# Output projection and FFN of a streaming encoder block: split fp32r products replaced by plain f32 products in column tiles

### What is the reference?

```python
        o = jnp.concatenate([y_rwkv, y_mla], axis=-1) @ w_out[l]
        x = x + gate_m * rms_norm(o, g_post_mix[l])

        h = rms_norm(x, g_pre_ffn[l]) * (1.0 + scale_f) + shift_f
        o = conv_ffn(h, w_ffn_up[l], conv_w[l], conv_b[l], w_ffn_down[l])
        x = x + gate_f * rms_norm(o, g_post_ffn[l])
...
def conv_ffn(h, w_ffn_up, conv_w, conv_b, w_ffn_down):
    S = h.shape[1]
    u = h @ w_ffn_up
    up = jnp.pad(u, ((0, 0), (CONV_WIDTH - 1, 0), (0, 0)))
    uc = conv_b + conv_w[CONV_WIDTH - 1] * u
    for j in range(CONV_WIDTH - 1):
        uc = uc + conv_w[j] * up[:, j:j + S]
    gate, val = jnp.split(uc, 2, axis=-1)
    return (jax.nn.gelu(gate, approximate=True) * val) @ w_ffn_down
```

### What does the change do?

Output projection and FFN multiply plain f32 throughout; rounding, remainders, their buffers and their semaphores are gone. The 64 own tokens are a stationary tile of 64 columns: two such tiles, with the same tokens and different weight columns, write the two partition halves of one PSUM bank. The 2 halo tokens are multiplied apart, in stationary tiles of 32 columns (30 of them zero), four side by side over the partitions. Row data (gates, x, u) lie accordingly in 128 partitions x 1024, with the halo rows in tiles of their own; sums of squares over a row are put together by small matmuls. The stream has 16 slots. The order of units is the same. The core of the diff (norms, gates and the layout of host data are left out):

```diff
-SLOTS = 10
+SLOTS = 16
 EARLY_SLOTS = 8
-LATE_FROM = 6
-HSLOTS = 4
...
+def SLOT_OF(n):
+
+    return n % SLOTS
...
-        m["stream"] = [early[:, n, :] for n in range(EARLY_SLOTS)] + [late[:, n, :] for n in range(SLOTS - EARLY_SLOTS)]
+        behind, _ = mem.put("stream_z", [P, 4, SUNIT], F32, mem.z)
+        late, _ = mem.put("stream_late", [P, 2, SUNIT], F32, mem.ring)
+        spare, _ = mem.put("stream_spare", [P, 2, SUNIT], F32, mem.spare)
+        m["stream"] = [early[:, n, :] for n in range(EARLY_SLOTS)] + [behind[:, n, :] for n in range(4)]
+        m["stream"] += [late[:, n, :] for n in range(2)] + [spare[:, n, :] for n in range(2)]
...
-        def remainder(eng, n):
-
-            eng.wait_ge(s["w_hi"], n - KD + 1)
-            eng.tensor_tensor(w_lo(n), m["stream"][SLOT_OF[n]], w_hi[:, n % HSLOTS, :].bitcast(F32),
-                              ALU.subtract).then_inc(s["w_lo_pool" if on_pool(n) else "w_lo_dve"], 1)
...
         def _(sp):
             for n in range(EARLY_SLOTS, UNITS):
-                if stood_before(n) is None:
-
-                    sp.wait_ge(s["gate_m"], NB)
-                    sp.wait_ge(s["gate_f"], NB)
-                else:
-
-                    sp.wait_ge(s["used"], stood_before(n) + 1)
+                if n >= SLOTS:
+                    sp.wait_ge(s["used"], n - SLOTS + 1)
                 load_stream(sp, m, d, n)
...
-            pool.memset(hid[:], 0.0).then_inc(s["zeroed"], 1)
-
-            for n in range(KD, UNITS):
-                if on_pool(n):
-                    remainder(pool, n)
+            pool.memset(yh[:], 0.0).then_inc(s["zeroed"], 1)
+            pool.memset(h2_halo[:], 0.0).then_inc(s["zeroed"], 1)
...
         def _(pe):
-            def use(n, lhs, b0, first, last):
-
-                wait_stream(pe, n)
+            def of_rows(n, lhs, first, last):
+
                 for i in range(NB):
-                    mm = pe.matmul(bank[b0 + i][0:N, :], lhs, m["stream"][SLOT_OF[n]][:, cols(i)], start=first,
-                                   stop=last)
+                    for h in range(2):
+                        mm = pe.matmul(bank[i][HALF[h], :], lhs, stream[SLOT_OF(n)][:, cols(2 * i + h)], start=first,
+                                       stop=last)
+                return mm
+
+            def loaded(n):
+
+                pe.wait_ge(m["stream_loaded"][SLOT_OF(n)], 16 * (n // SLOTS + 1))
...
+            for k in range(KD):
+                loaded(k)
+                of_rows(k, y(k)[:, OWN], k == 0, k == KD - 1)
+                if k == 0:
+                    pe.wait_ge(s["yh"], 2)
+                for j in range(QUADS):
+                    mm = pe.matmul(bank[2][quad(j), :], yh[:, k, :], stream[SLOT_OF(k)][:, cols(j)], start=k == 0,
+                                   stop=k == KD - 1)
                 mm.then_inc(s["used"], 1)
-
-            def use_split(n, parts):
-
-
-                pe.wait_ge(s["w_hi"], n - KD + 1)
-                for b, hi, lo, at, first, last in parts:
-                    pe.matmul(bank[b][0:N, :], hi, w_hi[:, n % HSLOTS, at:at + T], start=first, stop=False)
-                for b, hi, lo, at, first, last in parts:
-                    pe.matmul(bank[b][0:N, :], lo, w_hi[:, n % HSLOTS, at:at + T], start=False, stop=False)
-                wait_lo(pe, n)
-                for b, hi, lo, at, first, last in parts:
-                    mm = pe.matmul(bank[b][0:N, :], hi, w_lo(n)[:, at:at + T], start=False, stop=last)
+                if k == 2:
+                    mod_rows(2 * KD, 4)
+                    mod_rows_halo(2 * KD, 6)
...
+            def up(g, i):
+
+                n = up_unit(g, i)
+                loaded(n)
+                w = stream[SLOT_OF(n)]
+                b, b_halo = (4, 5) if g % 2 == 0 else (2, 3)
+                for x in range(2):
+                    k = 2 * i + x
+                    if g == 0:
+                        pe.wait_ge(s["h2_act" if k // 4 % 2 else "h2"], k // 8 * 4 + k % 4 + 1)
+                    for h in range(2):
+                        pe.matmul(bank[b][HALF[h], :], h2[:, k, :], w[:, cols(2 * x + h)], start=k == 0, stop=k == KD - 1)
+                if g == 0 and i == 0:
+                    pe.wait_ge(s["h2_halo"], 1)
+                for x in range(2):
+                    k = 2 * i + x
+                    for j in range(QUADS):
+                        at_ = 2 * x * T + j * T // 2
+                        mm = pe.matmul(bank[b_halo][quad(j), 0:T // 2], h2_halo[:, k, :], w[:, at_:at_ + T // 2],
+                                       start=k == 0, stop=k == KD - 1)
                 mm.then_inc(s["used"], 1)
 
+            def down(g, i):
+
+                n = down_unit(g, i)
+                loaded(n)
+                of_rows(n, hid[:, g % 2, i, :], g == 0 and i == 0, g == FGROUPS - 1 and i == DNU - 1)\
+                    .then_inc(s["used"], 1)
...
+            def turn(g):
+
+                pe.wait_ge(s["u"], 2 * g + 2)
+                if g:
+                    pe.wait_ge(s["gate_c2"], 4 * g)
+                    pe.wait_ge(s["val_c2"], 4 * g)
+                for x in range(2):
+                    for j in (2 * x, 2 * x + 1):
+                        pe.matmul(tokens(j)[:, :, OWN], u[:, g % 2, j * P:(j + 1) * P],
+                                  con(m, "ident").rearrange("p (b t) -> p b t", b=2), start=True, stop=True)
+                    for y_ in range(2):
+                        of = con(m, "corner", 2 * QUADS).rearrange("p (b x t) -> p x b t", b=2, x=2)[:, x]
+                        mm = pe.matmul(tokens(2 * x + y_)[:, :, 0:HALO], u_halo[:, g % 2, y_ * P:(y_ + 1) * P], of,
+                                       start=True, stop=True)
+                    mm.then_inc(s["uturned"], 1)
+
...
-            def round_weights(n):
-
-                wait_stream(act, n)
-                if n >= KD + HSLOTS:
-                    act.wait_ge(s["used"], n - HSLOTS + 1)
-                act.activation(w_hi[:, n % HSLOTS, :], m["stream"][SLOT_OF[n]], ACT.Copy).then_inc(s["w_hi"], 1)
...
             def keep_rows(g):
 
+                b, b_halo = (4, 5) if g % 2 == 0 else (2, 3)
                 act.wait_ge(s["used"], up_unit(g, UPU - 1) + 1)
-                for b in range(2):
+                if g >= 2:
+                    act.wait_ge(s["uturned"], 2 * (g - 1))
+                act.activation(u[:, g % 2, :], bank[b][:], ACT.Copy).then_inc(s["u"], 1)
+                act.activation(u_halo[:, g % 2, :], bank[b_halo][:, 0:T // 2], ACT.Copy).then_inc(s["u"], 1)
...
+            for g in range(FGROUPS):
+                keep_rows(g)
+                begin_conv(g)
+                gelu(g)
...
+                dve.wait_ge(s["gelu"], g + 1)
+                dve.wait_ge(s["val_c2"], 4 * g + 4)
+                dve.tensor_tensor(hid[:, g % 2], gate[:], val[:], ALU.mult).then_inc(s["hid"], 1)
...
```

More of the change, by code:

```diff
@@ L1632, in stage_ffn @@
     N = NT_OWN
-    NB = D // T
-    names = ("rows", "gate_m", "gate_f", "gain", "vecs", "sq", "ss", "root", "rstd",
[3 rows of a table removed]
-             "hid_hi", "hid_lo")
+    NB = D // T // 2
+    QUADS = D // T
+    names = ("rows", "gate_m", "gate_f", "gain", "vecs", "zeroed", "yh", "sq", "sq_halo", "total", "root", "rstd",
+             "scaled", "x1", "x1_halo", "sq2", "sq2_halo", "total2", "root2", "rstd2", "inv", "turned", "turned_halo",
+             "h2", "h2_act", "h2_scaled", "h2_halo", "used", "u", "uturned",
+             "gate_at", "gate_c1", "gate_c2", "gelu", "val_at", "val_c1", "val_c2", "hid", "sq3",
+             "total3", "root3", "rstd3", "scaled3", "x2")
@@ L1674, in cols, with quad @@
             return slice(i * T, (i + 1) * T)
[L1676 to L1690, removed]
-        def remainder(eng, n):
-            eng.wait_ge(s["w_hi"], n - KD + 1)
-            eng.tensor_tensor(w_lo(n), m["stream"][SLOT_OF[n]], w_hi[:, n % HSLOTS, :].bitcast(F32),
-                              ALU.subtract).then_inc(s["w_lo_pool" if on_pool(n) else "w_lo_dve"], 1)
+        def quad(j):
+            return slice(j * P // QUADS, (j + 1) * P // QUADS)
         def conv(n, f):
@@ L1706, in down_unit, with tokens, halo_columns @@
             return KD + min(g + 2, FGROUPS) * UPU + g * DNU + i
+        def tokens(j):
+            at_ = j % 2 * 2 * N
+            return bank[6 + j // 2][:, at_:at_ + 2 * N].rearrange("p (b t) -> p b t", b=2)
+        def halo_columns(a):
+            return a.rearrange("p (j k) -> p k j", k=4).rearrange("p k (j t) -> p k j t", t=1)\
+                .broadcast_to([P, 4, QUADS, HALO])
         @blk.sync
@@ L1755, in mod_rows @@
[L1755 to L1784, removed]
@@ L1786, in _, with mod_rows @@
-            pe.wait_ge(s["turned"], NB)
+                    for h in range(2):
[4 more added lines that the diff above has]
+                pe.wait_ge(m["stream_loaded"][SLOT_OF(n)], 16 * (n // SLOTS + 1))
+            def mod_rows(c0, b0):
+                for k in range(4):
+                    for j in range(QUADS):
```

(231 more changed lines are left out.)

216 lines of the change are left out of this document (47 added, 169 removed), and 3 rows, old and new, of the table names.

### What does the profiler show before the change?

How to read it: one execution, slowest core, us unless ns; L and a number is a source line. 1 busy time by engine, 2 the same in 40 slices (tenths; PEclk the granted TensorE clock), 3 DMA queues, 4 the chain that set the end, 5 groups by cost and what they waited for, 6 DMA issues and landing times. The chain is left out here.

```text
span 1347.8 us, 22789 instructions; the slowest of 8 cores (1334.5 to 1347.8 us)
## 1 busy us (share of the span) xinstructions
PE 1144.9 (85%) x9870; PEld 725.0 (54%) x9870; DVE 898.7 (67%) x1045; ACT 573.1 (43%) x802; POOL 353.7 (26%) x108
## 2 busy tenths in 40 slices
PE   4467689999989999999679999597779897898976
PEld 1234347777767777777446443354445454454543
DVE  6756746778567787786331410657797878988786
ACT  4211124444424434342222310466566665676654
POOL 0411012122011121112410000144445544455443
PEclk9788889999889999999769999698899989999999
DMA  9899944566454565646439057487889988899870
GB/s 292 293 329 340 342 160 136 197 197 218 158 198 159 204 214 201 204 175 214 148 108 337 0 168 258 184 308 239 291 289 319 307 287 290 294 328 307 291 255 16
DMA packets 47451, 311.82 MB, mean 231 GB/s; under 512 B 5297, under 2 KB 5297, under 8 KB 14897
## 3 DMA queue, kind: packets, MB, share of 16 engines
q1 hardware_dynamic: 46976, 308.22, 67.1%
q10 hardware_dynamic: 375, 2.15, 0.6%
HBM read 309.30 MB, written 1.05 MB: 230 GB/s over the span
## 5 line engine op out<-in xcount | busy, mean ns | idle before, releaser
L763 DVE CUSTOM_DVE_ANT_0 work<-work,vec 128x2048 f32<-128x2048 f32 x96 | 244.8, 2556 | 48.5 <-DMA work<-in_w_mod 48.4
L1695 DVE TENSOR_TENSOR ff_stream_lo<-work,ff_w_hi 128x2048 fp32r<-128x2048 f32 x70 | 237.7, 3430 | 57.6 <-ACT ff_w_hi L1842 57.6
L1695 POOL TENSOR_TENSOR ff_stream_lo<-work,ff_w_hi 128x2048 fp32r<-128x2048 f32 x36 | 180.7, 5020 | 279.7 <-ACT ff_w_hi L1842 279.7
L1842 ACT ACTIVATE ff_w_hi<-work 128x2048 fp32r<-128x2048 f32 x106 | 199.7, 1911 | 68.7 <-PE banks L1752 68.7
L549 POOL TENSOR_TENSOR w_lo<-w_raw,w_hi 128x1024 fp32r<-128x1024 f32 x42 | 105.8, 2523 | 437.8 <-ACT w_hi L569 437.8
L1752 PE MATMUL banks<-ff_stream_lo,ff_h_hi 128*66 128x512 f32 x288 | 85.3, 421 | 58.5 <-DVE ff_stream_lo L1695 57.6
L1084 PE MATMUL banks<-h_hi,w_hi 128*128 128x512 f32 x272 | 118.8, 437 | 3.4 <-DVE z L748 1.7
L1084 PE MATMUL banks<-h_hi,w_lo 128*128 128x512 f32 x272 | 117.9, 434 | 0.0
L1084 PE MATMUL banks<-h_lo,w_hi 128*128 128x512 f32 x272 | 111.9, 412 | 0.0
L1747 PE MATMUL banks<-ff_w_hi,ff_h_hi 128*66 128x512 f32 x352 | 106.2, 428 | 1.5 <-ACT ff_w_hi L1842 1.4
L1749 PE MATMUL banks<-ff_w_hi,ff_h_lo 128*66 128x512 f32 x352 | 102.8, 417 | 0.0
(11 more groups left out here) (277 smaller groups left out, 1941.0 us busy)
## 6 DMA issues: line engine op xcount, KB each, us to landing
work<-in_w_mod SPq DMA_DIRECT2D x96, 1024.0 KB, 7.1
work<-in_w_up SPq DMA_DIRECT2D x72, 1024.0 KB, 7.1
work<-in_w_down SPq DMA_DIRECT2D x34, 1024.0 KB, 7.6
w_raw<-in_w_in SPq DMA_DIRECT2D x42, 512.0 KB, 5.4
stream_late<-in_w_up SPq DMA_DIRECT2D x16, 1024.0 KB, 7.1
piece<-in_pieces SPq DMA_DIRECT2D x16, 896.0 KB, 11.4
work<-in_w_out SPq DMA_DIRECT2D x14, 1024.0 KB, 23.5
stream_late<-in_w_down SPq DMA_DIRECT2D x10, 1024.0 KB, 7.3
```

The lines of the kernel that those rows point to most:

```text
L763: dve.tensor_tensor_reduce(buf[:, u % MSLOTS, :], buf[:, u % MSLOTS, :], silu[:], 1.0, vec(m, "b_mod", c), ALU.mult, ALU.add, accum_out=m[ ...
L1695: eng.tensor_tensor(w_lo(n), m["stream"][SLOT_OF[n]], w_hi[:, n % HSLOTS, :].bitcast(F32), ALU.subtract).then_inc(s["w_lo_pool" if on_pool ...
L1842: act.activation(w_hi[:, n % HSLOTS, :], m["stream"][SLOT_OF[n]], ACT.Copy).then_inc(s["w_hi"], 1)
```

### How long did it take before?

| | before |
|---|---|
| time, median of 3 runs | 1345.69 us (1344.23 to 1346.92) |
| profiled execution, its own time | 1349.58 us |
| span of its slowest core (core 4) | 1347.8 us |
| spans of all eight cores | 1334.5 to 1347.8 us |
| busy: PE, PEld, DVE, ACT, POOL | 1144.9, 725.0, 898.7, 573.1, 353.7 us |
| HBM read | 309.30 MB |

### What was expected?

The prediction took memory to bound the stage: loads from 787 us, 432 to 438 us for 140 units, the last landing near 1222, then about 12 us, sum 1236. It predicted 1238 us, range 1222 to 1278.

### What happened to the run time?

Run time went down by 7.8%.

| | before | changed |
|---|---|---|
| median | 1346.31 us (4 runs) | 1251.96 us (4 runs, 1243.21 to 1370.2) |
| ratio, 95% interval | | 0.9219 [0.917, 0.9267] |
| profiled execution, its own time | 1349.58 us | 1243.68 us |
| span of its slowest core | 1347.8 us (core 4) | 1241.9 us (core 1) |

Two of the four runs of the changed kernel (1260.24 and 1370.2 us) showed a lower granted clock on the cores of one die or of both and count for the median only; the two that are compared with the kernel before took 1243.21 and 1243.68 us.

The account below looks back on a forecast made before the run.

Parts of the forecast that it names:

- the old stage stood close to the memory, not at it: FFN before, 865 to 1302 us: moved only 289 GB/s, DMA share 0.84, against 344 GB/s with the DMA engines full.
- an up unit would cost 2.7 us, a down unit 1.7: TensorE in the FFN: own tokens 4 x 0.43 = 1.7 us a unit; an up unit adds about 1.0 us of halo.
- the memory sets the pace: FFN: a unit takes 3.08 us to load at 340 GB/s; TensorE's eleven groups need 315 us, with turns about 335.
- the last load would land near 1222 us: Weight stream from 787 us: 140 units, 146.8 MB, at 335 to 340 GB/s take 432 to 438 us.
- 12 us behind the last load: End of the kernel: one unit and a final norm with half as many steps, about 12 us against 46 before.
- sixteen slots let the loads run on: Weight stream: with sixteen slots instead of ten, loads run from 787 us without a stop; no separate gain given.
- The strong one: FFN: column tiles don't overlap for 512-column products; FFN 770 us, kernel ends near 1650; slower overall was given 0.04.
- The mild one: FFN up units: 32-column halo tiles overlap only in pairs; up unit 3.5 us, kernel ends near 1280; no own chance given.

### Why was the prediction right?

**What was forecast.** 1238 us, between 1222 and 1278. The two runs of the changed kernel that are compared took 1243.21 and 1243.68 us (ratio 0.9219, interval 0.917 to 0.9267); the median of all four is 1251.96 us.

**Main cause.** Two plain f32 products with 64 stationary columns run side by side on TensorE, at the price of one. A weight unit in plain f32 then costs TensorE 1.79 us (a down unit) or 2.87 us (an up unit, with its halo products), about what the three fp32r products cost (2.76 us). So the split can go, and with it the rounding on ScalarE and the remainders on VectorE and GpSimd; for those of VectorE TensorE had waited 66 us in the FFN's 437 us. The loads no longer stand still for TensorE, and the stage runs at the pace of the memory. The numbers that show it: with the split dropped and the tile of 66 columns kept, a unit cost 3.44 us, and the kernel gained only 0.5% (1340.9 us, ratio 0.9955), though TensorE no longer waited. Plain f32 in column tiles with ten slots brought the ratio to 0.9401, and sixteen slots to 0.9219. With the tiles kept but all of the FFN's own products sent to one half, four products took 3.57 us instead of 1.87 and the kernel 1448.95 us (one run). Neither split products in column tiles nor sixteen slots with the 66-column tile were tried; that the slots would gain nothing in the latter is argued, not shown (TensorE was busy there without a pause from 1000 to 1100 us).

**Step: the old stage stood close to the memory, not at it.** Right. It moved 289 GB/s in the FFN; the new one moves 335 GB/s from 785 to 1231 us with the DMA engines busy 0.99 of the time.

**Step: an up unit would cost 2.7 us, a down unit 1.7.** The overlap is right, a term is missing: 2.87 and 1.79 us. The forecast priced the own products at 0.43 us for each two instructions, and that is what they cost: with the halo products left out, four up units in a row took 6.87 us, 1.72 us each. What it put at nothing is the change of tile form: beside halo products the same four products took 1.87 us, 0.15 us more. The halo's sixteen instructions took 1.00 us and eight of them 0.57 us, so a quarter-wide instruction costs 0.43 / 8 = 0.054 us and the change back about 0.14 us. The forecast's 1.0 us for the halo hit this, but it stood there without working; four side by side at 0.43 / 2 us would have given 0.86 us. The Trainium skill, "TensorEngine Tiling (Array Packing)", Overview, gives up to 2 times for tiles of at most 64 and up to 4 times for at most 32. The trace agrees with these as bounds, changes of form included: 3.57 / 1.87 = 1.9 times for the halves, and for the quarters 3.4 times, as sixteen instructions at 0.43 / 2 us each would take 3.4 us in a row and took 1.00 us.

**Step: the memory sets the pace.** Right, but by little. Taking 1.0 us of TensorE's work off nearly every up unit left the time where it was (1248.46 us, ratio 0.9245, with an interval of 0.9209 to 0.9281 that overlaps the changed kernel's). Halving the bytes of each FFN load gave only some 14 us (1231.74 us, ratio 0.911). The forecast's 335 us of TensorE's work in the FFN were too few: a group of eight up and four down units with its turn took 31.8 us, 350 us for eleven; 0.15 us in each of 88 up units, 13 us, are the changes of tile form. That didn't reach the time, as twelve loads take 37.0 us at 340 GB/s. But TensorE begins the FFN some 70 us after the loads begin, with units in store, so the two end close together: with whole loads its last product was done at 1232.8 us, with half loads at 1221.0 us.

**Step: the last load would land near 1222 us.** Off by 9 us; it landed at 1230.8 us. The sum had counted the 140 weight units (146.8 MB) and left out the rows of gates and x that the stage also loads: in all 149.4 MB passed from 785 to 1231 us, and 2.1 MB of rows alone are 6 us at 335 GB/s. The other 3 us are the rate: 335 GB/s was the low end of the 335 to 340 that were assumed. The Trainium skill, "HBM Reference", Specifications, puts a core's effective share at about 358 GB/s when both cores of a pair stream; this trace has 334 to 343 GB/s in its long stretches, somewhat under that.

**Step: 12 us behind the last load.** Right in size, 11.1 us. The forecast set it against the 46 us after 1302 us before, but the last load landed near 1310 us there, 38 us before the end, and the norm's halved steps saved little: 9.1 us now, 10.5 before. What went is TensorE's backlog behind the last load, some 27 us of units still to multiply before (1310 to 1337 us) and 2 us now.

**Step: sixteen slots let the loads run on.** Right, and a term by itself that the prediction hadn't priced: with ten slots the kernel took 1268.35 us, about 24 us more, a quarter of the whole gain; the loads fell to 49 GB/s for 20 us around the norms.

**The ways to slower that were named.** The strong one, that tiles wouldn't overlap and the kernel would end near 1650 us, named the right condition: with the overlap of the FFN's own products taken away and that of the halo kept, it took 1448.95 us. The mild one, halo tiles that overlap only in pairs, didn't come about: sixteen halo instructions took 1.00 us, where pairs would have needed 16 x 0.43 / 4 = 1.7 us.

### What carries over to other kernels?

A split into cheaper products has a second price in the engines that make the parts. When 64 rows or fewer are stationary, column tiles can make the plain f32 product cheap enough to do without the split. Read the price of one product from the trace before the split is dropped (here 3.44 us a unit without tiles, 1.79 to 2.87 us with them, against 3.08 us of load), and count the changes between tile forms (here 0.14 to 0.15 us each, two in every up unit). When a stream is to run at memory speed, count how far it can run ahead while TensorE pauses: here the slots had to span the norms. And sum all bytes of the stage, the small tensors too.

### What of the hardware was not expected

The order of the own products doesn't matter. With the two products of the upper half issued back to back and then the two of the lower half, four products still took 1.88 us, and the kernel 1251.43 us in one run. Products that were a whole f32 product apart in the program overlapped all the same. How TensorE picks them wasn't tried. What does matter is that both halves are there: with one half alone the same instructions took 3.57 us.

Going from one form of tile to the other costs TensorE 0.14 to 0.15 us. It shows as the difference between 1.87 us for four products beside halo products and 1.72 us without them.

Towards the end of the stage the load rate of the slowest core rose, to 356 and 360 GB/s from 1215 to 1225 us. Three other cores (2, 5 and 7) were finishing then: they moved 143, 206 and 82 GB/s from 1215 to 1220 us and at most 3 GB/s in the 5 us behind. That their share of the memory went to the rest fits, but no run tested it.
